# Inverting the attention denominators of every fourth chunk with one VectorE reciprocal in place of ScalarE's logarithm and exponential

### What is the reference?

```python
ms = jnp.stack(ms)                                             # (G,B,S,H)
wts = jnp.exp(ms - jnp.max(ms, axis=0, keepdims=True))
num = jnp.sum(wts[..., None] * jnp.stack(accs), axis=0)
den = jnp.sum(wts * jnp.stack(ls), axis=0)
attn = (num / den[..., None]).astype(xn.dtype).reshape(B, S, KV_W)
```

### Which lines change?

In chunks 2, 6, 10 and 14, ScalarE does nothing for the denominators. VectorE, ahead of the multiplication of that chunk, reads the denominators from PSUM and writes their reciprocal to the tile that the multiplication reads. The counts on ScalarE's semaphore are adjusted; the order of everything else is kept.

```diff
+REC = [c % 4 == 2 for c in range(16)]
+DENS = [sum(not REC[i] for i in range(c)) for c in range(17)]
...
         def act_den(a, c):
+            if REC[c]:
+                return
             a.wait_ge(p_pv, 3 * c + 3)
             if c >= 2:
                 a.wait_ge(v_fin, c - 1)
             a.activation(out=rdt[c % 2], in_=psb[6 + c % 2], func=AF.Ln).then_inc(a_den, 1)
-            a.wait_ge(a_den, 2 * c + 1)
+            a.wait_ge(a_den, 2 * DENS[c] + 1)
             a.activation(out=rdt[c % 2], in_=rdt[c % 2], func=AF.Exp, scale=-1.0).then_inc(a_den, 1)
...
         def dve_fin(v, c):
             h, r4 = c // 4, c % 4
-            v.wait_ge(a_den, 2 * c + 2)
+            if REC[c]:
+                v.wait_ge(p_pv, 3 * c + 3)
+                v.wait_ge(v_fin, c - 1)
+                v.reciprocal(out=rdt[c % 2], in_=psb[6 + c % 2]).then_inc(v_rec, 1)
+                v.wait_ge(v_rec, sum(REC[:c + 1]))
+            else:
+                v.wait_ge(a_den, 2 * DENS[c] + 2)
             v.tensor_tensor(out=attnT[:, h * 2048 + r4 * 512:h * 2048 + (r4 + 1) * 512], in0=psb[4 + c % 2], in1=rdt[c % 2],
                             op=ALU.mult).then_inc(v_fin, 1)
```

More of the change, by code:

```diff
@@ L231, in build_program @@
         v_poolw, v_ms, v_ssq, v_qs, v_tcopy = (sem("v_" + n) for n in ("poolw", "ms", "ssq", "qs", "tcopy"))
-        v_mask, v_fin, v_oadd, v_norm = (sem("v_" + n) for n in ("mask", "fin", "oadd", "norm"))
+        v_mask, v_rec, v_fin, v_oadd, v_norm = (sem("v_" + n) for n in ("mask", "rec", "fin", "oadd", "norm"))
         v_kc, v_qc, v_oc, v_cadd, v_act, v_out = (sem("v_" + n) for n in ("kc", "qc", "oc", "cadd", "act", "out"))
```

### What did one profiled run look like?

How to read it: one execution, slowest core, us unless ns; L and a number is a source line. 1 busy time by engine, 2 the same in 40 slices (tenths; PEclk the granted TensorE clock), 3 DMA queues, 4 the chain that set the end, 5 groups by cost and what they waited for, 6 DMA issues and landing times.

```text
span 1028.6 us, 17093 instructions; the slowest of 8 cores (1018.6 to 1028.6 us)
## 1 busy us (share of the span) xinstructions
PE 961.4 (93%) x5752; PEld 479.8 (47%) x5752; DVE 425.5 (41%) x935; ACT 402.1 (39%) x769; POOL 138.0 (13%) x209
## 2 busy tenths in 40 slices
PE   2798999999988899899896999999999999999998
PEld 0354455555447774444342444444444444444443
DVE  4365666666655464455665112121133212121111
ACT  3365555555558694467873211112030211111000
POOL 1255243333330000000000000010000000010000
PEclk9899999999999899999998999999999999999999
DMA  9989423000058879300400244439377244339371
GB/s 233 243 187 187 63 35 52 12 17 12 12 119 188 231 224 186 61 1 8 75 1 1 42 82 82 68 62 148 69 129 151 52 82 80 67 64 149 72 143 61
DMA packets 66003, 96.42 MB, mean 94 GB/s; under 512 B 28160, under 2 KB 39168, under 8 KB 63744
## 3 DMA queue, kind: packets, MB, share of 16 engines
q0 software_dynamic: 28624, 50.99, 32.2%
q1 hardware_dynamic: 36864, 44.20, 14.5%
q10 hardware_dynamic: 432, 0.16, 0.1%
HBM read 133.74 MB, written 12.58 MB: 142 GB/s over the span
## 4 chain that ended last, share of the span: by engine, by line
PE 77%; DMA 9%; DVE 6%; ACT 3%; issue 3%; POOL 1%; SPq 0%; ACTq 0%; DVEq 0%; POOLq 0%
PE psall L738 15%; PE psall L756 15%; PE psall L742 15%; PE psall L321 14%; PE psall L437 4%; DMA arena<-xt 3%; DMA arena<-v_scr 3%; PE psall L518 2%; DMA v_scr<-arena 2%; PE psall L478 2%; DVE arena L1160 2%; PE psall L404 2%; DVE arena L1209 2%; PE psall L422 1%; PE psall L414 1%
## 5 line engine op out<-in xcount | busy, mean ns | idle before, releaser
L321 PE MATMUL psall<-arena 128*128 128x512 bf16 x1032 | 240.2, 384 | 6.5 <-ACT arena L769 5.3
L738 PE MATMUL psall<-arena 128*128 128x512 bf16 x704 | 166.3, 379 | 1.2 <-DVE arena L1251 1.2
L742 PE MATMUL psall<-arena 128*128 128x512 bf16 x704 | 166.3, 379 | 0.0
L1431 DVE TENSOR_TENSOR arena<-arena,psall 128x512 bf16<-128x512 f32 x88 | 60.5, 688 | 244.8 <-PE psall L742 237.5
L756 PE MATMUL psall<-arena 128*128 128x512 bf16 x704 | 152.6, 379 | 0.0
L321 PEld LDWEIGHTS psall<-arena 128*128 128x128 bf16 x1032 | 97.8, 99 | 114.4 <-issue 14.2
L1114 ACT ACTIVATE arena<-psall 128x512 f32<-128x512 f32 x88 | 52.5, 597 | 243.2 <-PE psall L738 243.1
L738 PEld LDWEIGHTS psall<-arena 128*128 128x128 bf16 x704 | 68.9, 98 | 84.4 <-issue 1.6
L756 PEld LDWEIGHTS psall<-arena 128*128 128x128 bf16 x704 | 68.9, 98 | 83.0
L742 PEld LDWEIGHTS psall<-arena 128*128 128x128 bf16 x704 | 68.9, 98 | 83.1
L1160 DVE SCALAR_TENSOR_TENSOR arena<-psall,arena 128x128 bf16<-128x128 f32 x320 | 87.0, 343 | 12.0 <-ACT arena L815 10.9
(11 more groups left out here) (116 smaller groups left out, 933.8 us busy)
## 6 DMA issues: line engine op xcount, KB each, us to landing
arena<-w_gu_t POOLq DMA_DIRECT2D x22, 1024.0 KB, 8.6
arena<-w_in_t SPq DMA_DIRECT2D x12, 1024.0 KB, 13.6
arena<-w_d_t POOLq DMA_DIRECT2D x8, 1408.0 KB, 18.5
arena<-xr SPq DMA_DIRECT2D x4, 2048.0 KB, 17.7
outT<-arena SPq DMA_DIRECT2D x32, 256.0 KB, 2.6
arena<-xt POOLq DMA_DIRECT2D x7, 1024.0 KB, 17.2
v_scr<-arena SPq DMA_DIRECT2D x32, 128.0 KB, 4.5
arena<-v_scr SPq DMA_DIRECT2D x4, 1024.0 KB, 8.3
```

The costliest lines, as they stand in the source:

```text
L321: mm = t.matmul(psb[i % NB], lhsT=xs(T, kc), rhs=wch[c][:, kc * 512:(kc + 1) * 512], start=kc == 0, stop=kc == 7)
L738: mm = t.matmul(psb[gb], lhsT=wgu[wi][:, kc * 512 + fl * 128: kc * 512 + fl * 128 + 128], rhs=hnh[t2][:, kc * 512:(kc + 1) * 512], start=k ...
L742: mm = t.matmul(psb[ub], lhsT=wgu[wi][:, kc * 512 + 256 + fl * 128: kc * 512 + 256 + fl * 128 + 128], rhs=hnh[t2][:, kc * 512:(kc + 1) * 5 ...
L1431: v.tensor_tensor(out=actv[idx * 2 + fl][:, t2 * 512:(t2 + 1) * 512], in0=sgb[n % 2], in1=psb[(2 * n + 1) % 4], op=ALU.mult).then_inc(v_ac ...
```

### How fast was the old version?

| quantity | value |
|---|---|
| time, median of 3 runs | 1036.58 us (1027.66, 1036.58, 1160.55) |
| time of the profiled execution | 1030.14 us |
| its span, slowest core (all cores) | 1028.6 us (1018.6 to 1028.6) |
| TensorE busy | 961.4 us (93%) |
| VectorE busy | 425.5 us (41%) |
| ScalarE busy | 402.1 us (39%) |
| stretch of the dilated attention, from the first unit's exponential to the first output projection | 309.3 to 387.8 us |
| TensorE, VectorE, ScalarE busy from 337.5 to 388.1 us (50.6 us) | 48.44, 29.07, 42.23 us |

### What happened to the run time?

The kernel now needs 0.76% more time.

The changed kernel took 1039.72 us (median of 16 runs) against 1031.48 us (median of 16 runs of the kernel before). The ratio is 1.0076 with a 95% interval of 1.0055 to 1.0096, so the kernel became slower by 0.0076 x 1031.48 = 7.8 us. The profiled execution has a span of 1035.8 us (cores 1025.4 to 1035.8); its slowest core is core 6, where it was core 0 before.

What follows compares the result with a forecast made beforehand. The prediction took TensorE to set the pace (busy 48.44 of 50.6 us), with nothing behind having slack. Terms 2.9 + 2.9 + 1.4 - 1 = +6 us took 1031.5 us to 1038 us, range 1029 to 1046.

Steps and rivals of the forecast that it cites:

- A reciprocal of 3.5 us: VectorE's reciprocal, priced by no row: five passes as the middle between one (0.7 us) and eight (5.5 us).
- eight passes: Case of a reciprocal of 5.5 us on VectorE, from the skill's repeat count of 8: the sum would be +12 us.
- the next mask stands behind the reciprocal: In VectorE's in-order program the mask of unit 3c+6 follows the reciprocal; TensorE's values stall its length less 0.6 us.
- Chunk 2 costs nothing: The stall at chunk 2 falls ahead of TensorE's 5.7 us wait for the second head's values from DRAM.
- Chunks 6 and 10 stall 2.9 us each: At chunks 6 and 10 TensorE's values wait for the late mask, adding 2.9 + 2.9 us.
- The end of chunk 14 costs 1.4 us: Last two multiplications and first residual addition end about 392.8, not 390.80; the third projection could start at 391.4.
- ScalarE's relief gives back about 1 us: ScalarE saves 0.60 + 0.63 us in four chunks; worth at most TensorE's 2.7 us of mask waits, counted as 1 us.
- TensorE's clock: Named only in the strongest way to over 2% slower: falling in each long stall, reciprocal near 8 us, some 1057 us.

### Why was the prediction right, and where its terms were off?

The forecast was a slowdown of some 6 us, a time of 1038 us, within 2%. Measured were 7.8 us and 1039.72 us.

**The main cause is the 3.35 us reciprocal in VectorE's in-order program, which holds TensorE, the engine that sets the pace.** Without the reciprocal, and everything else as in the changed kernel, the ratio to the kernel before was 0.9989 (0.9959 to 1.0018); with it, 1.0076 (1.0055 to 1.0096). With a reciprocal of half the columns (1.75 us) the longest wait fell from 2.90 to 1.3 us and the ratio to 1.0008 (0.9975 to 1.0041). The mean of the eight cores' spans was 1022.0 us before, 1022.0 without the reciprocal, 1023.9 with half of it and 1032.1 with the whole.

Point by point:

- *A reciprocal of 3.5 us, taken as five passes of the 0.69 us multiplication, the middle between one and eight, with a stall of the reciprocal's length less 0.6 us behind it.* It took 3.35 us in every core, 3.35 / 0.69 = 4.9 multiplications of the same shape, and the full stall was 2.90 us, its length less 0.45. Nothing in the trace of before priced the reciprocal, so that the middle came this near is luck. The Trainium skill, page "VectorE: DVE Perf Modes", section "Walkthrough: the 8-slice pipeline in each mode", describes it as an iterative divide with a repeat count of 8; it gives no time. Taken as eight passes (an estimate, 5.5 us) that does not agree with the trace's 3.35 us; the measurement decides.

- *The stall comes about because the next mask stands behind the reciprocal.* This was right but not the whole condition. The same values also need the multiplication behind the reciprocal, because it frees the accumulators that they overwrite. With the reciprocal cut in two and the mask between the halves, the mask was ready 2.4 us ahead of the multiplication, and the values still waited up to 2.7 us; the ratio stayed at 1.0060 (1.0034 to 1.0086).

- *Chunk 2 costs nothing, since a 5.7 us wait for the second head's values from DRAM follows.* This step failed. That wait belonged to core 0 in that execution, where no other core waited over 1.7 us in all for those transfers. In the changed kernel the values behind chunk 2 waited 2.90 us in every core, and the longest wait for the transfers was 0.9 us. (Waits of 4 to 7 us for them were seen in one or two cores of some other runs, so they come and go.) The attention stage of core 0 grew by only 2.1 us (78.5 to 80.6) and the other seven by 5.3 to 14.3 us. But core 0's wait for the transfers was gone altogether, and a stall of 2.90 us ahead of it accounts for only about half of 5.7 us, so the two executions also differ in when the transfers landed. For the slowest core the step may have held in part: it was one with a long wait for these transfers in the trace of before (5.7 us) and in that without the reciprocals (6.6 us), and over all executions the time, which is that of the slowest core, rose by 7.8 us where the mean of the cores' spans rose by 10.1. That a stall hid in such a wait is not shown.

- *Chunks 6 and 10 stall 2.9 us each.* 2.90 us was the ceiling: at chunk 6 the waits were 0.98 to 2.90 us (mean of the cores 2.0), at chunk 10 1.42 to 2.90 us (mean 2.2). In core 2, TensorE had just stood still for 1.35 us without a wait that the profile names, came later to the values, and waited only 0.98 us for the mask.

- *The end of chunk 14 costs 1.4 us.* It was 0.7 us in every core: behind the reciprocal, the two last multiplications and the first two additions ran without gaps (in the slowest core from 392.69 to 395.17 us).

- *ScalarE's relief gives back about 1 us.* It gave back nothing measurable: with the relief alone, the reciprocals left out, the ratio's interval holds 1, and the waits for masks summed to 1.1 to 2.2 us a core against 1.2 to 2.7 before.

- *TensorE's clock was left out of the sum.* After a stall of 2.5 to 2.9 us it fell from 2.4 to 1.2 GHz in some cases and not in others: in core 0 the granted clock over the next 4 us was 0.59, 1.00 and 0.62 behind stalls of 2.90, 2.90 and 2.49 us. In the slowest core it fell behind all three stalls, to 0.50 over the 6 us behind the third, and the stage took 84.6 us there against a median of 79.5. With the waits filled by 2.7 us of matmuls that nothing reads, the stage's clock was 0.97 to 1.00 instead of 0.90 to 0.98, and the ratio 1.0043 (1.0019 to 1.0067). The intervals of the two ratios overlap, but the mean of the cores' spans was 2.2 us shorter (interval 1.1 to 3.2), so keeping TensorE busy through the same delay wins back about a fifth of the loss.

In sum, the means of the waits over the cores are 2.9 + 2.0 + 2.2 + 0.7 = 7.8 us. That this equals the 7.8 us of the slowest core proves nothing: the mean of the cores' spans rose by 10.1 us, the clock's loss stands beside the waits, and some of the waits replaced pauses that were there before. In the profiled executions the median stage grew by 6.6 us of idle time and 1.4 us of slower matmuls; how far the terms offset each other was not measured one by one. The mechanism of the forecast was right in the main, but that its total came so near is in part luck: a term that was counted as zero (chunk 2, 2.9 us), one counted as a gain (ScalarE, 1 us) and one left out (the clock) stood against terms that were too large (chunks 6, 10 and 14, by 0.9, 0.7 and 0.7 us).

### What carries over to other kernels?

When work moves to an engine that has time to spare, look at the longest single instruction and at what stands behind it in that engine's program: a 3.35 us instruction in a schedule that left 1.4 us between two masks (368.64 to 370.08 us in the trace of before) held the engine that sets the pace, though VectorE was busy for only 41% of the span. Before counting on a reordering, list all that the waiting instruction needs; a wait for several things is shown under the one that came last, and here a second condition (the accumulators coming free) was met only 0.6 us earlier. A wait seen in one core of one execution is no buffer to hide new work in.

### What did the runs show of the hardware that was not expected?

- VectorE's reciprocal from PSUM took 3.35 us for 128x512 and 1.75 us for 128x256 in f32, so (3.35 - 1.75) / 256 = 6.3 ns for each column and about 0.15 us beside that (an estimate from these two lengths). A multiplication of the same shape took 0.69 us, and the logarithm and exponential on ScalarE, which it replaced, 0.60 and 0.63 us.
- A TensorE that was nearly fully busy before lost half its clock for several us behind some waits of 2.5 to 2.9 us, and kept it behind others as long. Behind one wait of 2.90 us it was granted 0.59 over the next 4 us, behind the next of the same length 1.00. With the reciprocal cut in two, core 2 was granted 1.00 ahead of a shorter wait, of 1.73 us, and 0.67 over the 4 us behind it (a pause of 0.79 us came 2 us ahead of that wait). The rows of core 0 in the changed kernel, behind its waits of 2.90, 2.90 and 2.49 us (stretch, length, busy us and instructions of TensorE, its weight loads, VectorE, ScalarE, GpSimd, then granted clock, DMA share, GB/s):

```profile
331.50:335.50 4.00, 3.97 (x29) 3.18 (x30) 1.48 (x3) 1.02 (x1) 0.00 (x0) 0.59 1.05 221
352.90:356.90 4.00, 4.00 (x66) 3.42 (x67) 2.12 (x4) 2.05 (x2) 0.00 (x0) 1.00 0.96 279
372.70:376.70 4.00, 3.98 (x31) 3.24 (x32) 1.46 (x3) 1.02 (x1) 0.00 (x0) 0.62 0.93 385
```
